# An earlier root, later spatial weights and a narrow product of position sums in an eight-core gMLP and attention layer

## The diff under test

- `rms_of_x` moves ahead of the last of VectorE's four low parts of the VA weights. Keys and values leave PSUM in the order of slots 1, 4, 0, 2, 3.
- The keys of slots 0 and 1 are turned after step 3 of the projections, waiting for three slots to have left; those of slots 2 to 4 after step 5, waiting for all five.
- GpSimd masks the spatial weights only when block 0's queries are stacked, and ScalarE makes their high part after the first stacking of keys. Three small loads of GpSimd's come after its value steps.
- The position sums were a product over 128 rows (64 of them set to zero) with the table times the one-hot rows, 1024 columns in two halves of 512, giving the same sums on every row. Now the 64-row table, each head repeated 16 times over 128 columns, is multiplied with the 64x128 one-hot rows once: head h on rows 16h to 16h+15. One copy leaves PSUM in place of two, and the store to the scratch in HBM repeats each row eight times.

```diff
-        bias_rows = sb(over, "bias_rows", [P, H, P])
-        rel_rows = sb(over, "rel_rows", [P, H, P], F32R)
+        bias_row = sb(over, "bias_row", [P, P])
+        onehot_r = sb(over, "onehot_r", [2 * BUCKETS, P], F32R)
+        rel_wide = sb(over, "rel_wide", [2 * BUCKETS, P], F32R)
+        KV_ORDER = (1, 4, 0, 2, 3)
...
-                    sp.wait_ge(rows_set, 2)
-                    sp.dma_start(bias_scratch.ap().rearrange("h p j -> p h j"), bias_rows[:, :, :]).then_inc(bias_out, 16)
+                    sp.wait_ge(row_set, 1)
+                    sp.dma_start(bias_scratch.ap().rearrange("h (r i) j -> (h r) i j", i=H),
+                                 bias_row[:, :].unsqueeze(1).to_broadcast([P, H, P])).then_inc(bias_out, 16)
...
             def mask_ws():
                 pool.wait_ge(ws_in, 16)
+                pool.wait_ge(q_stacked, 1)
...
             def step_values():
                 pool.wait_ge(kv_copied, SLOTS)
-                pool.wait_ge(q_stacked, 1)
...
             mask_ws()
-            load_mix()
             split_ws()
             step_values()
             step_values_lo()
+            load_mix()
...
-            def sum_rel(half):
-                if half == 0:
-                    pe.wait_ge(rel_rest_set, 1)
-                    pe.wait_ge(rel_rows_set, 1)
-                else:
-                    pe.wait_ge(rows_set, 1)
-                pe.matmul(proj_b[:, :], ones[:, :],
-                          rel_rows[:, GH * half:GH * half + GH, :].rearrange("b h j -> b (h j)"),
-                          start=True, stop=True).then_inc(rel_summed, 1)
+            def sum_rel():
+                pe.wait_ge(rel_parts_set, 2)
+                pe.matmul(proj_b[:, 0:P], rel_wide[:, :], onehot_r[:, :], start=True, stop=True).then_inc(rel_summed, 1)
...
-                    if k == 2:
-                        sum_rel(0)
-                    if k == 4:
-                        sum_rel(1)
+                    if k == 3:
+                        sum_rel()
...
-                pe.wait_ge(kv_copied, SLOTS)
+                pe.wait_ge(kv_copied, (3, SLOTS)[part])
...
             at(3, turn_k, 0)
-            at(3, turn_k, 1)
+            at(5, turn_k, 1)
...
-            split_ws()
             for j in range(H // 2):
                 leave_q(j)
             stack_q_hi(0)
             stack_k_hi(0)
+            split_ws()
...
-                dve.tensor_tensor(rel_rows[0:2 * BUCKETS, :, :],
-                                  onehot[:, :].unsqueeze(1).to_broadcast([2 * BUCKETS, H, P]),
-                                  rel_parts[:, :].bitcast(F32).unsqueeze(2).to_broadcast([2 * BUCKETS, H, P]),
-                                  ALU.mult).then_inc(rel_rows_set, 1)
+                dve.tensor_copy(rel_wide[:, :].rearrange("b (h r) -> b h r", h=H),
+                                rel_parts[:, :].bitcast(F32).unsqueeze(2).to_broadcast([2 * BUCKETS, H, P // H])).then_inc(rel_parts_set, 1)
+                dve.tensor_copy(onehot_r[:, :], onehot[:, :]).then_inc(rel_parts_set, 1)
...
-            def copy_rel(half):
-                dve.wait_ge(rel_summed, half + 1)
-                dve.tensor_copy(bias_rows[:, GH * half:GH * half + GH, :],
-                                proj_b[:, :].rearrange("p (h j) -> p h j", h=GH)).then_inc(rows_set, 1)
+            def copy_rel():
+                dve.wait_ge(rel_summed, 1)
+                dve.tensor_copy(bias_row[:, :], proj_b[:, 0:P]).then_inc(row_set, 1)
...
-            dve.memset(rel_rows[2 * BUCKETS:P, :, :].bitcast(F32), 0.0).then_inc(rel_rest_set, 1)
...
-                if k == 5:
-                    copy_rel(0)
+                if k == 6:
+                    copy_rel()
...
-            copy_rel(1)
...
-            for i in range(PAIRS):
+            for i in range(PAIRS - 1):
                 split(VA, i)
             rms_of_x()
-            for slot in range(SLOTS):
+            split(VA, PAIRS - 1)
+            for slot in KV_ORDER:
                 leave_kv(slot)
```

More of the change, by code:

```diff
@@ L187, in build @@
             "gain_in", "ident_in", "consts_in", "onehot_in", "rel_in", "sinks_in", "ws_in", "bias_out", "bias_in", "halo_in"))
-        ones_set, keys_set, ws_masked, rel_rest_set, rel_rows_set, rel_summed, rows_set = (sem(s) for s in (
-            "ones_set", "keys_set", "ws_masked", "rel_rest_set", "rel_rows_set", "rel_summed", "rows_set"))
+        ones_set, keys_set, ws_masked, rel_parts_set, rel_summed, row_set = (sem(s) for s in (
+            "ones_set", "keys_set", "ws_masked", "rel_parts_set", "rel_summed", "row_set"))
         ws_hi_set, ws_lo_set, v_hi_set, v_lo_set, z_used = (sem(s) for s in (
@@ L439, in warm_up @@
                               start=True, stop=True)
-            def sum_rel(half):
-                if half == 0:
-                    pe.wait_ge(rel_rest_set, 1)
-                    pe.wait_ge(rel_rows_set, 1)
-                else:
-                    pe.wait_ge(rows_set, 1)
-                pe.matmul(proj_b[:, :], ones[:, :],
-                          rel_rows[:, GH * half:GH * half + GH, :].rearrange("b h j -> b (h j)"),
-                          start=True, stop=True).then_inc(rel_summed, 1)
+            def sum_rel():
+                pe.wait_ge(rel_parts_set, 2)
+                pe.matmul(proj_b[:, 0:P], rel_wide[:, :], onehot_r[:, :], start=True, stop=True).then_inc(rel_summed, 1)
             def sum_x():
-                pe.wait_ge(rows_set, 2)
+                pe.wait_ge(row_set, 1)
                 pe.wait_ge(x_sum_hi_set, 1)
@@ L1046, in leave_kv @@
             def leave_kv(slot):
-                if slot == 0:
+                if slot == KV_ORDER[0]:
                     dve.wait_ge(wq_used, KT)
```

## The program it belongs to

```python
def hybrid_layer(x, pre_g, w_in, ln_g, ln_b, w_s, b_s, sinks, rel_bias, w_out, post_g):
    h = rms_norm(x, pre_g)                                   # x: (1, 4096, 1024)
    a_uv, a_z, q, k, v, b_z = jnp.split(h @ w_in, splits, axis=-1)
    u, vv = jnp.split(jax.nn.gelu(a_uv), 2, axis=-1)         # 512 columns each
    # layer norm of vv, then in each chunk of 128 tokens, for each of 8 groups of 64 columns:
    #   mixed = tril(w_s[group]) @ vn + b_s
    y_a = chunked_spatial_gating(u, vv, ln_g, ln_b, w_s, b_s) * jax.nn.silu(a_z)
    # 8 query heads of 64, 2 key/value heads, window of 128, bias by T5 bucket of the distance
    #   logits = q k / 8 + rel_bias[t5_bucket(dist)], a learned sink in the softmax
    y_b = sliding_window_sink_attention(q, k, v, sinks, rel_bias) * jax.nn.silu(b_z)
    y = jnp.concatenate([y_a, y_b], axis=-1) @ w_out
    return x + rms_norm(y, post_g)
```

## Where the time went without the edit

| what | before |
|---|---|
| median of 3 runs | 214.0 us (213.6 to 228.85) |
| profiled execution: its own time, span in the trace | 210.07 us, 208.0 us |
| spans of the eight cores | 206.1 to 208.0 us |
| TensorE (PE) busy | 198.5 us, 95% |
| VectorE (DVE) busy | 149.1 us, 72% |
| ScalarE (ACT) busy | 116.3 us, 56% |
| GpSimd (POOL) busy | 45.7 us, 22% |
| chain that ended last | PE 70%, DVE 16%, DMA 5%, issue 4%, ACT 2% |

### Profiler output for the unedited kernel

The page is one execution under the profiler, slowest core; times in us unless marked ns, Lnnn a source line. Parts: engine busy times, 40 slices in busy tenths (PEclk is TensorE's granted clock), DMA queues, the critical chain, the costliest instruction groups (busy, mean ns, idle before and its releaser), DMA issues.

```text
span 208.0 us, 2752 instructions; the slowest of 8 cores (206.1 to 208.0 us)
## 1 busy us (share of the span) xinstructions
PE 198.5 (95%) x1011; PEld 166.7 (80%) x1011; DVE 149.1 (72%) x257; ACT 116.3 (56%) x217; POOL 45.7 (22%) x42
## 2 busy tenths in 40 slices
PE   7989999997999999999999999999999999999980
PEld 5778888985888878887778788888888888888880
DVE  2459998999699998796899979939643827261424
ACT  3389666444999549963995683485515561311110
POOL 1012001902020520240019943838000000000000
PEclk9999999999999999999999999999999999999997
DMA  4899993698000670000760203872029102222202
GB/s 129 221 313 294 314 301 136 132 219 331 24 3 0 146 257 0 0 3 0 184 221 22 82 2 82 231 190 106 0 46 305 56 0 101 101 101 104 101 0 101
DMA packets 14140, 25.78 MB, mean 124 GB/s; under 512 B 1376, under 2 KB 4128, under 8 KB 14128
## 3 DMA queue, kind: packets, MB, share of 16 engines
q1 hardware_dynamic: 13552, 24.55, 37.9%
q0 software_dynamic: 288, 0.60, 2.0%
q10 hardware_dynamic: 288, 0.46, 0.6%
HBM read 22.99 MB, written 2.62 MB: 123 GB/s over the span
## 4 chain that ended last, share of the span: by engine, by line
PE 70%; DVE 16%; DMA 5%; issue 4%; ACT 2%; SPq 1%; DVEq 0%
PE wide L430 21%; PE proj_b L430 19%; PE proj_a L430 19%; DMA wq_raw<-in_w_in 5%; DVE ring L1003 4%; PE wide L562 4%; PE pv L600 4%; DVE x_sum L989 2%; DVE xt L977 2%; PE wide L424 2%; PE pv L424 1%; PE pv L430 1%; DVE kv_tok L1049 1%; DVE q_t L1122 1%; SPq L288 1%
## 5 line engine op out<-in xcount | busy, mean ns | idle before, releaser
L430 PE MATMUL wide<-ring,yt 128*128 128x512 f32 (+1 forms) x216 | 44.6, 366 | 0.0
L430 PEld LDWEIGHTS wide<-ring,yt 128*128 128x128 f32 x216 | 37.3, 189 | 6.5
L1003 DVE TENSOR_TENSOR ring<-ring_raw,ring 128x1024 fp32r<-128x1024 f32 x24 | 32.3, 1371 | 5.9 <-ACT ring L685 5.8
L430 PE MATMUL proj_b<-ring,xt 128*128 128x512 f32 x144 | 35.3, 393 | 0.0
L430 PE MATMUL proj_a<-ring,xt 128*128 128x512 f32 x144 | 35.2, 393 | 0.0
L430 PEld LDWEIGHTS proj_a<-ring,xt 128*128 128x128 f32 x144 | 26.5, 188 | 5.5 <-ACT v_act L745 0.2
L430 PEld LDWEIGHTS proj_b<-ring,xt 128*128 128x128 f32 x144 | 26.6, 188 | 5.3
L685 ACT ACTIVATE ring<-ring_raw 128x1024 fp32r<-128x1024 f32 x24 | 24.4, 1052 | 6.2 <-DMA ring_raw<-in_w_out 6.1
L360 POOL TENSOR_SCALAR_AFFINE_SELECT probs_t<-probs_t 128x512 fp32r<-128x512 f32 x16 | 15.5, 984 | 47.3 <-ACT probs_t L685 45.1
L826 ACT ACTIVATE squares_out<-wide 128x512 f32<-128x512 f32 (+1 forms) x9 | 4.9, 549 | 28.8 <-PE wide L430 28.8
L496 PE MATMUL wide<-xt,wq 128*128 128x512 f32 x63 | 17.9, 392 | 0.0
(11 more groups left out here) (153 smaller groups left out, 327.0 us busy)
## 6 DMA issues: line engine op xcount, KB each, us to landing
ring_raw<-in_w_in SPq DMA_DIRECT2D x16, 512.0 KB, 7.5
ring_raw<-in_w_out SPq DMA_DIRECT2D x8, 512.0 KB, 5.1
wq_raw<-in_w_in SPq DMA_DIRECT2D x7, 384.0 KB, 9.5
xt_raw<-in_x_turned SPq DMA_DIRECT2D x7, 320.0 KB, 8.4
xs<-in_x_rows SPq DMA_DIRECT2D x4, 512.0 KB, 4.5
out<-xs SPq DMA_DIRECT2D x7, 256.0 KB, 2.1
ws_raw<-in_w_spatial SPq DMA_DIRECT2D x1, 512.0 KB, 14.6
bias_scratch<-bias_rows SPq DMA_DIRECT2D x1, 512.0 KB, 4.0
```

The source lines that it names most:

```text
L430: ins = pe.matmul(target, stationary(part), moving(w), start=(first and part == 0 and w == 0), stop=(last and part == 1))
L1003: dve.tensor_tensor(ring_part(ring, g, i, 1), ring_part(ring_raw, g, i, 1), ring_part(ring, g, i, 0).bitcast(F32), ALU.subtract).then_inc( ...
```

## Timing with the edit

The edit saved 1.8% of the run time.

The changed kernel takes 209.34 us in the median (9 executions), the kernel before 213.41 us (10 executions, those behind the 214.0 us of above among them). The ratio is 0.9821, with a 95% interval of 0.9789 to 0.9853: about 4 us faster. Each of the two kernels had one execution near 229 us, in which two cores of one die ran at a granted clock of about 0.86, and all ratios here leave such executions out.

The account below looks back on a forecast made before the run. TensorE, busy 198.5 of 208.0 us, was taken to bound the kernel. Wait of 1.5 us plus 0.35 us for the narrow product, less 0.25 us given back: 214.0 - 1.6 = 212.4 us, range 210.9 to 213.9 us.

Parts of the forecast that it names:

- TensorE bounds the kernel, and one wait is to be had: From 48 us on: TensorE, busy 198.5 of 208.0 us, waits only 1.5 us for keys and values, 0.2 for probabilities.
- The wait is worth 1.5 us: At TensorE's turn of keys, about 47 us: the wait of 1.5 us for keys and values should vanish.
- GpSimd's work lengthens VectorE's low parts by 2.8 us: VectorE's four low parts before keys and values: 7.74 us beside GpSimd, 4.9 us without, so about 2.8 us back.
- The narrow product saves TensorE 0.35 us: Position sums on TensorE: one narrow product in place of two of 512 columns saves about 0.35 us.
- About 2 us of VectorE's go with the wide position product: VectorE ahead of keys and values: about 2 us more go with the wide position product and its two copies.
- Something is given back in the first softmax, 0.25 us: First softmax: GpSimd's mask and split now fall beside it, with 0.8 us of slack; 0.25 us taken as lost.
- The way to the other side: First softmax: GpSimd's 4.7 us delay it in full, slack covers 0.8, TensorE waits 3.9 us; about 216.0 us, slower.

Follow-up runs that it names:

- either other part alone: Kernel before with only the order of VectorE's and TensorE's lists changed: 212.53 us, ratio 0.9949; or with only the narrow position product: ratio 0.9856.

## Looking back

### Why the prediction was wrong in its size and right in its place

The forecast was 212.4 us, with a range of 210.9 to 213.9 us; the measured 209.34 us lies below it. The main cause of the measured gain is that TensorE's wait for keys and values after the first projections is gone on all eight cores, and above all its long tail: in the kernel before, an execution commonly has a core on which this wait is 2 to 3 us, and the clock of TensorE then often falls to its lower level for a few microseconds. Over 24 executions of the kernel before and 9 of the changed one the change took about 1.5 us off the middle core (208.0 to 206.6 us) and 4.3 to 4.7 us off the slowest one (211.6 and 212.0 us in two sessions, to 207.3 us), and it is the slowest one that sets the time. A second profile of the kernel before, of an execution of 213.91 us, shows it: five cores spanned 205.6 to 207.9 us, and three with waits of 2.0 to 3.1 us there 209.8 to 211.9 us, two of them at a granted clock that averaged 0.68 to 0.89 over the 4 us stretches behind the wait. The change, and the later spatial weights alone (209.84 us against 213.57 us of the kernel before in the same session), leave no such wait on any core of their traces.

- **TensorE bounds the kernel, and one wait is to be had.** Right. With repeats of one copy on VectorE that put a wait of 0.9 us back on the usual core of the changed kernel (and lengthened a later one by about 0.4 us), the kernel took 212.01 us, and with 3.2 us 215.09 us, against 209.34 us.
- **The wait is worth 1.5 us.** This is the step that failed. The 1.5 us was the wait of the slowest core in one profiled execution, and it was taken off a median that was measured on others. That execution took 210.07 us, the median was 214.0 us then and 213.41 us with more executions: 3.3 us that the first profile could not contain. In the second profile they were longer waits on an unlucky core (3.1 us in place of 1.5 us on the slowest core) and the clock behind them, a term that the prediction did not have (1.7 us by the granted clock, 1.6 us by the starts of the products). What was priced fits the middle core, which gained about 1.5 us; the slowest, which sets the time, gained 4.3 to 4.7 us. The sign for it stood in the page before: a profiled execution nearly 4 us under the median means that the profile shows a lucky one.
- **GpSimd's work lengthens VectorE's low parts by 2.8 us.** Right: four took 7.74 us before, 4.7 us in the changed kernel and 4.63 us with GpSimd's spatial weights later and nothing else changed. Two of the four had grown from about 1.2 us: the one beside the mask to 2.11 us, the one beside the split to 3.43 us. By the Trainium skill, "GPSIMD Engine Reference", section "Key points", GpSimd shares its SBUF interfaces with VectorE and contends with VectorE instructions that have two SBUF inputs; the low parts are such instructions, and the trace agrees.
- **The narrow product saves TensorE 0.35 us.** Wrong: it saves nothing. Two products of 512 columns cost 0.24 us each, the one of 64 rows and 128 columns about 0.45 us, with a gap before it and a longer matmul behind it. The longer matmul stands behind narrow products of 128 rows too, so it is not owed to the 64 rows; the gap may be. By the Trainium skill, "TensorEngine Tiling (Array Packing)", section "Key Properties", a change of the tiling mode drains TensorE. If a product of 64 rows among products of 128 is such a change, the gap of 0.21 us before it, where 0.12 us is usual, agrees; no run here separates the rows from the columns.
- **About 2 us of VectorE's go with the wide position product, ahead of the same wait.** Right in place and nearly in size: 1.7 us went. With the position product changed alone the kernel took 210.84 and 209.93 us, with waits of 0 to 1.6 us. In the whole change this and the later spatial weights work on the same wait, so their gains do not add up.
- **Something is given back in the first softmax, 0.25 us.** The size was near and the place was not. The slack before the first turn of probabilities only went from 0.8 to 0.6 us. A new wait of 0.2 us on seven cores (0.4 us on one) stands at ScalarE's reading of a projection, whose list now has the high part of the spatial weights, waiting for GpSimd's mask, ahead of it; with the spatial weights later and nothing else changed it is there too, and with either other part alone it is not. Counted by starts, from the first turn of probabilities to the first product with values, it takes 0.37 us (10.14 us for 9.77 us).
- **The way to the other side (GpSimd's 4.7 us delay the softmax).** Did not come about: mask and split took 1.09 and 2.41 us there, and about half of the split runs while VectorE is idle, waiting for scores.

The two profiled executions by themselves are accounted for: the spans differ by 0.9 us, TensorE's first wait for weights ended 0.4 us later in the one after, and 1.5 us of wait less the new 0.2 us is 1.3 us.

What the runs do not settle is how the 4 us divide between longer waits and clock over many executions. The slowest core had a mean granted clock below 0.988 in 14 of the 24 executions of the kernel before, and no core had in the 9 of the changed one; but the mean does not show every fall, and the waits were read only in the two profiled ones. Nor do the runs say how the parts would share the gain if one were taken out of the whole change; that was not tried.

### What to carry to other kernels

Before a wait is priced from a profile, set the profiled execution's own time beside the median: if it is shorter by more than the change is meant to bring, the rows of the usual execution are not the ones in hand, and the waits of all cores, or of a second profile, are needed. On eight cores the slowest one sets the time, so slack before a point that follows late loads is worth more than the mean wait says: here the change took about 1.5 us off the middle core and over 4 us off the slowest. Move GpSimd's large SBUF operations away from VectorE's large ones with two inputs in SBUF, and price a matmul by the distance of starts around it, not by its columns.

### What the runs showed of the hardware

- An idle TensorE loses clock afterwards, not always, and not in proportion. Behind a wait of 3.2 us the granted clock fell on six cores of eight in the same execution; behind single waits of 2.0 us it fell on two cores, and behind 2.3 us (with 0.4 us some microseconds before it) on one it did not. Where it fell, to 0.50 in one stretch of 2 us, it cost 1.4 to 1.6 us: from the first turn of keys to the first scores TensorE took 5.4 to 5.6 us on the eleven cores where it fell, and 4.0 to 4.1 us on the others. By the Trainium skill, "TensorE: Matmul & The Clock Gate", section "What's actually happening", the slow rate is the default and activity releases it; the traces agree in that the clock fell behind idle time and was back at 1.00, with TensorE at work, by 56 us in all stretches shown.
- A matmul of 64 rows by 128 columns between matmuls of 128 rows cost about 0.45 us at full clock, more than one of 128 rows by 512 columns, 0.24 us. About 0.1 us of it is a longer matmul behind it, and that stands behind products of 128 rows and 2 columns too (0.32 us from start to start for 0.23 us).
- GpSimd and VectorE pay for each other when VectorE's operation has two inputs in SBUF: GpSimd's split of the spatial weights took 2.90 us beside VectorE's low parts and 2.41 us away from them, its mask, with one input, 1.82 and 1.09 us, and the four low parts 7.74 and 4.7 us.
